# Two transformer layers on one core: RWKV inverse one level shorter, square sums in column strips, experts' up matrices in four-row packets, earlier semaphore clears

**Trace summary.** The page is one execution under the profiler, slowest core; times in us unless marked ns, Lnnn a source line. Parts: engine busy times, 40 slices in busy tenths (PEclk is TensorE's granted clock), DMA queues, the critical chain, the costliest instruction groups (busy, mean ns, idle before and its releaser), DMA issues.

```text
span 1539.3 us, 29282 instructions
## 1 busy us (share of the span) xinstructions
PE 1399.3 (91%) x11755; PEld 1242.7 (81%) x11755; DVE 781.9 (51%) x1645; ACT 462.6 (30%) x890; POOL 77.4 (5%) x77
## 2 busy tenths in 40 slices
PE   5899888789997999999969998878999989999997
PEld 3699765679964999999948996556999579999996
DVE  3462577766666345122454418687666573532123
ACT  1433446523302211111243334572432122111102
POOL 1000230000000100000000004200000001000000
PEclk9999988799998999999979998878999989999998
DMA  9833362311113499998462333632110326999951
GB/s 311 298 110 96 110 227 63 112 27 30 49 40 112 111 298 296 293 294 291 165 219 85 117 119 113 213 112 40 25 52 4 109 66 211 292 295 296 295 173 42
DMA packets 200053, 238.99 MB, mean 155 GB/s; under 512 B 36116, under 2 KB 160744, under 8 KB 199736
## 3 DMA queue, kind: packets, MB, share of 16 engines
q1 hardware_dynamic: 196736, 228.35, 46.8%
q0 software_dynamic: 1664, 7.63, 1.6%
q10 hardware_dynamic: 1512, 1.08, 0.3%
HBM read 232.96 MB, written 6.44 MB: 156 GB/s over the span
## 4 chain that ended last, share of the span: by engine, by line
PE 77%; DVE 12%; DMA 4%; issue 3%; ACT 3%; SPq 1%; ACTq 0%; POOLq 0%; DVEq 0%; POOL 0%
PE ps L750 61%; PE ps L754 5%; PE ps L756 4%; PE ps L755 4%; PE ps L762 2%; DMA ring<-in_w_in 1%; ACT ar_a L2099 1%; DMA ring<-in_ada_w 1%; DVE sml L1662 1%; DVE h_t L1617 1%; DMA h_t<-inverse_blocks 1%; ACT ar_a_r L2099 1%; DVE y_t L1789 1%; DVE y_t L1786 1%; SPq L599 1%
## 5 line engine op out<-in xcount | busy, mean ns | idle before, releaser
L750 PE MATMUL ps<-h_t,ring 128*128 128x128 f32 x2688 | 310.1, 277 | 5.0 <-ACT h_t L2099 5.0
L750 PEld LDWEIGHTS ps<-h_t,ring 128*128 128x128 f32 x2688 | 306.6, 194 | 5.4 <-issue 5.4
L750 PE MATMUL ps<-y_t,ring 128*128 128x128 f32 (+1 forms) x1600 | 242.2, 309 | 0.4
L750 PEld LDWEIGHTS ps<-y_t,ring 128*128 128x128 f32 x1600 | 201.2, 192 | 34.6 <-issue 1.8
L2099 ACT ACTIVATE ar_a<-ps 128x384 f32<-128x384 f32 (+3 forms) x198 | 79.9, 452 | 483.4 <-PE ps L750 398.1
L2035 DVE TENSOR_TENSOR ar_a<-ps,ar_a 128x256 f32<-128x256 f32 x42 | 17.8, 425 | 248.0 <-ACT ar_a L2099 248.0
L756 PE MATMUL ps<-ar_a_r,ring_r 128*128 128x384 f32 x368 | 124.2, 337 | 0.0
L750 PE MATMUL ps<-h_t,ar_a 128*128 128x128 f32 x720 | 92.3, 286 | 11.0 <-DVE h_t L1760 11.0
L750 PEld LDWEIGHTS ps<-h_t,ar_a 128*128 128x128 f32 x720 | 88.4, 201 | 13.2 <-DVE h_t L1760 12.2
L754 PE MATMUL ps<-ar_a_r,y_t_r 128*128 128x384 f32 x280 | 95.2, 340 | 2.9 <-PE ps L756 2.4
L755 PE MATMUL ps<-ar_a_r,y_t_r 128*128 128x384 f32 x280 | 93.6, 334 | 0.0
(11 more groups left out here) (330 smaller groups left out, 2132.7 us busy)
## 6 DMA issues: line engine op xcount, KB each, us to landing
ring<-in_moe_w SPq DMA_DIRECT2D x126, 1024.0 KB, 5.6
ring<-in_ada_w SPq DMA_DIRECT2D x48, 1024.0 KB, 6.2
ring<-in_w_in SPq DMA_DIRECT2D x24, 1024.0 KB, 7.1
ring<-in_w_out SPq DMA_DIRECT2D x8, 1024.0 KB, 5.8
h_t<-inverse_blocks SPq DMA_DIRECT2D x12, 384.0 KB, 4.4
inverse_blocks<-zeros POOLq DMA_DIRECT2D x1, 2322.0 KB, 13.2
cst<-shape_constants POOLq DMA_DIRECT2D x1, 1539.0 KB, 6.9
out<-ar_a POOLq DMA_DIRECT2D x3, 512.0 KB, 2.9
```

What stands on the lines that cost most here:

```text
L750: return pe.matmul(out, lhsT, rhs, start=start, stop=stop)
```

**Starting point.**

| | us |
|---|---|
| Three runs: median (lowest, highest) | 1547.35 (1542.58, 1548.9) |
| The profiled execution's own time | 1541.31 |
| Its span in the profile | 1539.3 |
| TensorE busy with matmuls | 1399.3 (91% of the span) |
| TensorE on the chain that ended last | 77% |
| VectorE busy | 781.9 (51%) |
| ScalarE busy | 462.6 (30%) |
| GpSimd busy | 77.4 (5%) |
| DMA moved | 238.99 MB, mean 155 GB/s |

**Computes.**

```
def rmsnorm(x, g): xf * rsqrt(mean(xf * xf) + eps) * g

# RWKV, token by token, six heads of 64, forwards and backwards
def step(S, inp):
    r_t, w_t, k_t, v_t, kk_t, kka_t = inp
    sa = einsum('bhvk,bhk->bhv', S, kk_t)
    S = S * w_t - sa[..., None] * kka_t + v_t[..., None] * k_t
    return S, einsum('bhvk,bhk->bhv', S, r_t)

# experts
hid = silu(einsum('td,edf->tef', t, moe_w1)) * einsum('td,edf->tef', t, moe_w3)   # 1024 -> 256
y = einsum('tef,efd->td', hid * gate[:, :, None], moe_w2)                         # 256 -> 1024
```

**Patch.** It has four parts.

1. Of an expert's two up matrices (1024 rows of 1 KB) a partition now takes four neighbouring rows in one piece of 4 KB. The token-major copy of the activations is written in the matching order of features, through a PSUM view with a stride of four elements.
2. Both sums of squares put the eight chunks into four strips of 32 output rows, two chunks on each strip, which ScalarE copies out, and one more product with ones adds the strips.
3. Eight of the fourteen semaphores that were cleared while the engines meet are cleared shortly before.
4. In RWKV, level 6 is gone, and with it product X of level 5. The second half of `u` comes by substitution: `ua` is the first half (64 rows, the last ones in the backward direction), `ub` is the off-diagonal block times it and is added to `rh`, and `uc` is the second half.

```diff
@@ -221,18 +221,18 @@
         for d in range(2):
             jobs += [(f"{n}{s}{2 * d + h}", "a") for n in ("L2", "M1", "M2") for h in range(2)]
         jobs += part(2, KD) if s == 0 else []
-        for lv in range(4, 7):
+        for lv in (4, 5):
             jobs += [(f"W{s}{lv}{g}", "v") for g in range(4)]
             if lv == 5 and s > 0 and view == "emptied":
                 jobs += last(s - 1)
             for g in range(4):
-                jobs += ([(f"X{s}{lv}{g}", "a")] if lv < 6 else []) + ([(f"T{s}{lv}{g}", "a")] if lv > 4 else [])
+                jobs += [(f"{'XT'[lv - 4]}{s}{lv}{g}", "a")]
             if lv == 4 and s == 0:
                 jobs += [("on0", "a"), ("on1", "a")]
             if lv == 5 and s == 1:
                 jobs += [("rfin0", "a"), ("rfin1", "a")]
-        jobs += [(f"rh{s}{g}", "v") for g in range(4)] + (last(s) if view == "claimed" else [])
-        jobs += [(f"u{s}{g}", "v") for g in range(4)] + (lt(s + 1) if s < 2 else [])
+        jobs += [(f"rh{s}{g}", "v") for g in range(4)] + [(f"ua{s}{g}", "v") for g in range(4)] + (last(s) if view == "claimed" else [])
+        jobs += [(f"{n}{s}{g}", "v") for n in ("ub", "uc") for g in range(4)] + (lt(s + 1) if s < 2 else [])
...
@@ -476,7 +478,9 @@
                                       "pad_zero", "y_zero", "hg_v")
         kept = ("par_in", "bc_in", "init_in", "wsmall_in", "xin_in", "tok_done", "passed")
         till_experts = [S[n] for n in names if n not in in_experts + kept]
-        till_end = [S[n] for n in names if n in in_experts]
+        at_barrier = before_layers + ("v_chain", "a_chain", "ys_hi")
+        over_early = [S[n] for n in names if n in in_experts and n not in at_barrier]
+        till_end = [S[n] for n in at_barrier]
...
@@ -615,14 +619,17 @@
                         sp.dma_start(diag_put[48 * d:48 * d + 48, s], inv_b[64 * d:64 * d + 48, s]).then_inc(S["inv_out"], 16)
                     sp.wait_ge(S["inv_out"], 32 * s + 32)
                     if s > 0:
-                        sp.wait_ge(S["bank_full"], table[f"u{s - 1}3"].n + 1)
+                        sp.wait_ge(S["bank_full"], table[f"uc{s - 1}3"].n + 1)
                     for d, m in ((0, m_x), (1, m_xt)):
                         sp.dma_start(m[:, 2 * d:2 * d + 2].rearrange("p g i t -> p (g i) t"), diag_get[s, :, 6 * d:6 * d + 6]).then_inc(S["inv_in"], 16)
 
                 def expert_part(k, e, i):
                     src = A[("moe_w1", "moe_w3", "moe_w2")[i]].rearrange("l e a b -> (l e) a b")[bass.ds(l * EXPERTS + e, 1)]
                     sp.wait_ge(ring_free, before + (k + 1))
-                    sp.dma_start(slot8(k) if i < 2 else slot2(k), src.rearrange("a (c p) n -> p (a c) n", p=P)).then_inc(ring_full[k % RING], 16)
+                    if i < 2:
+                        sp.dma_start(slot2(k), src.rearrange("a (h p c) n -> p (a h) (c n)", h=2, p=P)).then_inc(ring_full[k % RING], 16)
+                    else:
+                        sp.dma_start(slot2(k), src.rearrange("a (c p) n -> p (a c) n", p=P)).then_inc(ring_full[k % RING], 16)
 
                 spilled = {}
...
@@ -728,6 +735,10 @@
                 g.wait_ge(S["place_ready"], 1)
                 for s in till_experts:
                     g.sem_clear(s)
+                g.wait_ge(S["bank_full"], table["un0"].n + 1)
+                g.wait_ge(S["emptied_v"], table["yt51"].count)
+                for s in over_early:
+                    g.sem_clear(s)
                 clear(l + 1, till_end)
...
@@ -815,16 +826,27 @@
                     if q < ADA_GROUPS:
                         ada_rows(q, q > ADA_EARLY)
 
+                def square_sums(name, ready, sq, owed):
+
+                    b = claim(name)
+                    for c in range(KD):
+                        pe.wait_ge(S[ready], c + 1)
+                        m = 32 * (c % 4)
+                        i = mm(b[m:m + 32, 0:NT], ones[:, 0:32], sq[:, c, :], c < 4, c >= 4)
+                        if owed and c == 0:
+                            used(i)
+                    full(i)
+
+                def total(name, strips):
+
+                    pe.wait_ge(S["emptied_a"], table[strips].count)
+                    b = claim(name)
+                    full(mm(b[:, 0:NT], ones, rs[:, :]))
+
                 ada_rows(0)
-
-                b = claim("sum1")
-                for c in range(KD):
-                    pe.wait_ge(S["stats_sq"], c + 1)
-                    i = mm(b[:, 0:NT], ones, sq8[:, c, :], c == 0, c == KD - 1)
-                    if c == 0:
-                        used(i)
-                full(i)
+                square_sums("sum1", "stats_sq", sq8, True)
                 ada_rows(1)
+                total("tot1", "sum1")
                 ada_rows(2, True)
 
                 pe.wait_ge(S["par_in"], l * (16 * 23) + 16 * 23)
...
@@ -1149,14 +1171,12 @@
                             pe.wait_ge(S["emptied_v"], table[f"W{s}{lv}{g4}"].count)
                             if lv == 5:
                                 pe.wait_ge(S["xt_ready"], 4 * s + g4 + 1)
-                            elif lv == 6:
-                                pe.wait_ge(S["emptied_a"], table[f"T{s}5{g4}"].count)
-                            if lv < 6:
+                            if lv == 4:
                                 b = claim(f"X{s}{lv}{g4}")
                                 for j in range(NJ):
                                     i = mm(b[:, P * j:P * j + P], m_xt[:, g4, j, :], m_nw[:, g4, j, :])
                                 full(i)
-                            if lv > 4:
+                            if lv == 5:
                                 b = claim(f"T{s}{lv}{g4}")
                                 for j in range(NJ):
                                     i = mm(b[:, P * j:P * j + P], m_nw[:, g4, j, :], m_xt[:, g4, j, :])
...
@@ -1192,6 +1212,17 @@
                         pe.wait_ge(S["l2_masked"], 4 * s + g4 + 1)
                         for j in range(NJ):
                             i = mm(rhb[g4][:, 64 * j:64 * j + 64], m_l2[:, g4, j, :], vt(g4 // 2, 2 * j + g4 % 2), s == 0 and j == 0, j == NJ - 1)
+                        full(i)
+
+                    early = lambda g4: half[g4 // 2]
+                    late = lambda g4: half[1 - g4 // 2]
+                    pe.wait_ge(S["emptied_a"], table[f"T{s}53"].count)
+                    for g4 in range(4):
+                        pe.wait_ge(S["emptied_v"], table[f"rh{s}{g4}"].count)
+                        r = early(g4)
+                        b = claim(f"ua{s}{g4}")
+                        for j in range(NJ):
+                            i = mm(b[r, 64 * j:64 * j + 64], m_xt[r, g4, j, r], rhs_b[r, g4, j, :])
                         full(i)
 
...
@@ -1214,18 +1245,25 @@
                             for par_ in range(2):
                                 mm(ryb[d][half[par_], P * j:P * j + P], vt(d, 2 * j + par_), m_m2[:, 2 * d + par_, j, :], s == 0 and j == 0, False)
 
-                    pe.wait_ge(S["emptied_a"], table[f"T{s}63"].count)
                     for g4 in range(4):
-                        pe.wait_ge(S["emptied_v"], table[f"rh{s}{g4}"].count)
-                        b = claim(f"u{s}{g4}")
+                        pe.wait_ge(S["emptied_v"], table[f"ua{s}{g4}"].count)
+                        r, q = early(g4), late(g4)
+                        b = claim(f"ub{s}{g4}")
                         for j in range(NJ):
-                            i = mm(b[:, 64 * j:64 * j + 64], m_xt[:, g4, j, :], rhs_b[:, g4, j, :])
+                            i = mm(b[q, 64 * j:64 * j + 64], m_lt[r, g4, j, q], nu_b[r, g4, j, :])
+                        full(i)
+                    for g4 in range(4):
+                        pe.wait_ge(S["emptied_v"], table[f"ub{s}{g4}"].count)
+                        q = late(g4)
+                        b = claim(f"uc{s}{g4}")
+                        for j in range(NJ):
+                            i = mm(b[q, 64 * j:64 * j + 64], m_xt[q, g4, j, q], rhs_b[q, g4, j, :])
                         full(i)
                     if s < 2:
                         for d in range(2):
                             row_halves("LT", s + 1, d, f_be, f_al)
                     for d in range(2):
...
@@ -1286,11 +1324,8 @@
                 pe.wait_ge(S["bank_full"], table[f"out{KD - 1}"].n + 1)
                 pe.sem_inc(ring_free, 4)
 
-                b = claim("sum2")
-                for c in range(KD):
-                    pe.wait_ge(S["x2_ready"], c + 1)
-                    i = mm(b[:, 0:NT], ones, sq2[:, c, :], c == 0, c == KD - 1)
-                full(i)
...
@@ -1874,13 +1909,21 @@
                         masked(s, "L2", m_l2, g4, "l2_masked")
                     for g4 in range(4):
                         masked(s, "M2", m_m2, g4, "m2_masked")
+                    for g4 in range(4):
                         b = filled(f"rh{s}{g4}")
```

(46 more changed lines are left out.)

**Predicted.** The prediction took TensorE to bound most stages; 30 us from RWKV, 4 from the second sums, 2 from the first sum and 1 from the clears made 37 us less, so 1510 us, with a range of 1498 to 1523.

**After the run.** The edit saved 2.6% of the run time.

The changed kernel takes 1506.03 us (median of four runs, 1500.91 to 1508.55) against 1546.29 us before (four runs). The ratio is 0.9737 with a 95% interval of 0.9701 to 0.9773, so the change takes away about 40 us (35 to 46). The profiled executions differ by 37.7 us in their spans.

A forecast was written before the change was run, and what follows sets the result against it.

The forecast's parts named there:

- main term: RWKV on TensorE: a net gain of 5 us per tile, 30 us over six tiles, of 37 us in all.
- TensorE bounds RWKV, and a tile loses three level products and u for three half-tile products: RWKV tile: loses 8.3 us of level products and 2.89 us of u, gains 4.4 us of half-tile products; 6.8 us left.
- New waits take back 1.8 us per tile: RWKV tile: VectorE's masks behind level 5, the copy of rh and small VectorE passes cost 1.8 us, leaving 5 us net.
- A broken stream may lower the granted clock: Stages after RWKV: clock some per cent lower, with 2.9 us half-tile products and 4 us waits; about 1560 us, slower at 0.02.
- The second sum gives 2 us per layer: Second sum of squares on the chain: 5.41 us becomes some 3.5 us behind the last chunk, 2 us less, twice.
- The first sum gives 2 to 3 us at the start of the second layer and nothing in the first: First sum, 16 of 112 records before the next weight load: 2 to 3 us; nothing in layer one, where weights still arrive.
- The early clears give 1 us: Meetings of the engines: eight clears of about 0.07 us at each of two meetings give 1 us.
- Four-row packets give nothing: Experts' weight loads: larger packets give no gain, as the experts' stage is TensorE's own time.

**Why the prediction held, and where a step of it was off.**

The prediction was 1510 us, within 1498 to 1523, by a sum of 37 us; 1506.03 us were measured, 40 us less than before. Its size and its main term were right, but in the main term two sizes were off in opposite directions: the waits were put too high, and the falls of the clock within RWKV were not counted. The main cause of the measured outcome is the shorter RWKV inverse: alone it made the kernel 35 us faster (1547.12 to 1511.32 us, ratio 0.9776, 0.9739 to 0.9812), and all that was changed besides it made 6.5 us (ratio 0.9958, 0.9938 to 0.9979).

- *TensorE bounds RWKV, and a tile loses three level products and u for three half-tile products: 6.8 us.* This was right. Three products of 2.68 us from start to start, and `u` (the inverse times the right-hand sides) with 2.82 us, are gone; the three small products that replace `u`, `ua`, `ub` and `uc`, take 4.04 us. That is 6.8 us per tile. The single sizes were all a little high (2.76, 2.89 and 4.4 us for the three) and cancel, which is luck.
- *New waits take back 1.8 us per tile, which leaves 5 us a tile and 30 us in all.* This term was too large. The middle tile went from 41.27 to 35.25 us, 6.02 less, so its waits take 0.8 us, and TensorE's idle time in it rose from 0.64 to 1.41 us. The whole of RWKV went from 126.7 to 107.1 us in each layer of the two profiles, 39.3 us in all. The masks and copies of VectorE that I feared were mostly done in time; TensorE waited 0.46 us in front of `ua` in the first tile, and for the decay of the state 0.72 us in the second tile and 0.62 in the third. In the first tile, 1.2 of the 7.4 us come from the granted clock at its start (its first two products took 8.13 us before and 6.95 after, with the same records) and not from the change.
- *A broken stream may lower the granted clock.* I had it only as the way to a slower kernel, at the following stages. A fall to 1.2 GHz happened within RWKV, behind the 0.72 us wait, in three of eight profiled layer passes with the new part; it made the middle tile 39.97 us long in place of 35.25. At that rate falls cost 2 x 3/8 x 4.72 = 3.5 us per execution, an estimate from few passes. Over all profiled passes RWKV took 126.4 us in the mean of the four with the old part and 109.4 in the mean of the eight with the new one, 34 us per execution, which agrees with the 35 us that the part is worth by itself. So the trace of one lucky execution (39.3 us) overstates what the part brings. That the wait brings on the fall is argued from its place and not shown, as five passes had the same wait and no fall.
- *The second sum gives 2 us per layer.* It gives 1.55 us (6.67 to 5.12 us). Strips, copy and total took 3.85 us from the start of the first strip (454.61 to 458.46), where the eight full products took 5.41 and I had put 3.5. The Trainium skill's page "TensorEngine Tiling (Array Packing)", section "Theoretical Speedup", allows up to four times for outputs of at most 32 columns. The traces agree: the same 16 records take 5.41 us as full products and 2.30 us in strips where the strips also hold the wait for the last chunk, and 5.43 against 1.47 us, 3.7 times less, at the start of the second layer.
- *The first sum gives 2 to 3 us at the start of the second layer and nothing in the first.* From the end of the clears to the first narrow product it was 39.1, 37.1 and 37.2 us in three kernels with the old sum, and 35.1, 34.8 and 35.8 us in three with the new one: 2.6 us in the mean. In the kernel before, part of the old sum ran at the lower clock (6.56 us for what took 5.43 in the two others). With the first sum alone put back, TensorE's 112 records in front of the weight load took 9.83 us, and 5.48 in the changed kernel; the load behind them took 6.61 and 8.68, so about half of the 4.3 us is lost again, and 2.1 us are left. In the first layer the same point came 57.32 us behind the start before and 57.14 after.
- *The early clears give 1 us.* The piece from the first transposes behind the experts to the end of the clears went from 24.97 to 24.41 us; twice, that is 1.1 us.
- *Routing*, which the sum left out, is 0.95 us shorter in each layer (45.13 and 44.92 to 44.18 and 43.97 us). The router's first product accounts for it: 6.88 us before and 5.82 after in the first layer, for the same 16 records, with a granted clock of 0.58 in the 4 us at its start before and 1.00 after. Why the clock was up there stays open: the product took 5.81 or 5.82 us in all six layer passes of the kernels with both the new RWKV and the new second sum, and 6.87 to 7.11 in the six others.
- *Four-row packets give nothing.* The experts took 227.98 and 227.80 us; the DMA share fell from 0.85 to 0.79 beside a TensorE that was busy for all but 1 us.
- *What no step spoke of:* in the profile of the changed kernel attention was 5.7 us longer in each layer. The change isn't needed for that. With only the RWKV part changed, all that ran up to the end of the first layer's attention was as before, PSUM banks included, and attention took 63.65 us there against 56.22. Over six profiles it ranges from 55.48 us at a granted clock of 0.84 to 63.65 at 0.74. The kernel before had short ones (56.2 us) in its profile, an execution of 1541.31 us where the median of 13 is 1547.12. So the 11.4 us in the comparison of the two traces are no measure of what the change does to attention.

By the parts' own terms the sum is then 34 us for RWKV, 3.1 and 2.6 for the two sums and 1.1 for the clears, 41 us, against 40 us measured (35 to 46). The last three make 6.8 us, against 6.5 measured with the RWKV part put back.

The Trainium skill's page "TensorE: Matmul & The Clock Gate", section "What's actually happening", says that the clock is gated between 1.2 and 2.4 GHz by recent activity, and that the gate's schedule is free-running and doesn't restart with the kernel, so that the same kernel meets it at different points. The traces agree as far as they go: behind the 0.72 us wait in RWKV the granted clock is 0.50 in some passes and 1.00 in others of the same instructions, and the three passes with a fall are, of those eight, the ones in which the clock had risen last in the first tile (its second product 3.01 to 3.03 us, against 2.84 to 2.92 in the five others). What the runs don't settle is whether filling the 0.72 us wait would keep the clock up in every pass: that wasn't tried, and three falls in eight passes against none in four are few.

**What to carry to other kernels.**

In a stretch where TensorE is busy all the time, a block inverse that is only applied once doesn't need its last doubling: two small triangular steps with the half-size inverse replace it, and the level's products, also the one that only fed it, fall away. What that costs are short waits between small products and VectorE. Filling them with independent products is worth a try: here the clock fell behind a wait of 0.72 us in three of eight passes, and each fall cost 4.7 us. That filling the wait prevents it was not tried. And before a difference between two traces is put down to a change, compare the granted clock of stretches with the same instructions, or the two layers of one trace.

**What the runs showed of the hardware.**

- The same 385 matmul records with the same VectorE and ScalarE work took from 55.48 to 63.65 us, with mean granted clocks of 0.84 and 0.74. In this stretch TensorE is busy for 77 to 81% of the time, in small pieces.
- A wait of 0.72 us behind several microseconds of full work was followed by about ten microseconds at 1.2 GHz in some passes, and by none in others of the same kernel (39.97 and 35.25 us for the same tile in the two layers).
- Products of 64x64 on a quarter of the array, issued 24 at a time, took 1.24 to 1.53 us for 24 records, about half of the 2.82 us that full-size ones of the same 64 columns took.
- Packets of 4 KB in place of 1 KB lowered the DMA engines' busy share from 0.85 to 0.79 at the same 272 GB/s.
